# Combining the expert rows and the last layer norm: from TensorE and ScalarE sums to VectorE statistics with GpSimd's gain and bias

**Profile.** The page is one execution under the profiler, slowest core; times in us unless marked ns, Lnnn a source line. Parts: engine busy times, 40 slices in busy tenths (PEclk is TensorE's granted clock), DMA queues, the critical chain, the costliest instruction groups (busy, mean ns, idle before and its releaser), DMA issues.

```text
span 1224.5 us, 15230 instructions
## 1 busy us (share of the span) xinstructions
PE 1109.1 (91%) x5727; PEld 901.6 (74%) x5728; DVE 675.9 (55%) x957; ACT 476.9 (39%) x607; POOL 135.7 (11%) x125
## 2 busy tenths in 40 slices
PE   5899999999999997999899989829999999999844
PEld 1498889999999984566766668727888778777721
DVE  0499992211211214466736239664478887978628
ACT  1531222233222234211612000224468888877614
POOL 3000000000000000000002128500011121120130
PEclk9899999999999998999999999859999999999968
DMA  9744642222222621004411151423789999999743
GB/s 323 254 166 156 227 137 65 75 70 70 69 78 95 188 69 64 6 1 103 145 69 69 69 190 68 189 59 132 273 298 385 393 381 381 387 390 388 297 146 134
DMA packets 110891, 216.11 MB, mean 176 GB/s; under 512 B 3425, under 2 KB 44629, under 8 KB 110841
## 3 DMA queue, kind: packets, MB, share of 16 engines
q1 hardware_dynamic: 103661, 190.65, 44.0%
q0 software_dynamic: 4592, 15.40, 3.7%
q10 hardware_dynamic: 2592, 9.44, 1.9%
HBM read 193.92 MB, written 21.55 MB: 176 GB/s over the span
## 4 chain that ended last, share of the span: by engine, by line
PE 60%; DMA 15%; DVE 14%; ACT 5%; issue 4%; SPq 1%; POOL 0%; POOLq 0%; DVEq 0%; ACTq 0%
PE bank L959 14%; PE bank L960 13%; PE bank L961 13%; DMA z<-w_gate 12%; PE bank L1235 4%; DVE g_hl L1693 2%; PE bank L1110 2%; DVE z L1422 2%; PE bank L950 2%; ACT g_hl L845 2%; DMA r<-w_ada 2%; PE bank L1237 1%; PE bank L979 1%; DVE r L1516 1%; PE bank L1128 1%
## 5 line engine op out<-in xcount | busy, mean ns | idle before, releaser
L959 PE MATMUL bank<-hT_hi,w_hl 128*128 128x320 f32 x832 | 258.5, 311 | 1.1 <-DVE w_hl L1378 1.1
L960 PE MATMUL bank<-hT_lo,w_hl 128*128 128x320 f32 x832 | 257.0, 309 | 0.0
L961 PE MATMUL bank<-hT_hi,w_hl 128*128 128x320 f32 x832 | 255.2, 307 | 0.0
L959 PEld LDWEIGHTS bank<-hT_hi,w_hl 128*128 128x128 f32 x832 | 156.6, 188 | 7.3 <-issue 5.2
L961 PEld LDWEIGHTS bank<-hT_hi,w_hl 128*128 128x128 f32 x832 | 156.6, 188 | 0.0
L960 PEld LDWEIGHTS bank<-hT_lo,w_hl 128*128 128x128 f32 x832 | 156.3, 188 | 0.0
L1378 DVE TENSOR_TENSOR w_hl<-r,w_hl 128x1024 fp32r<-128x1024 f32 x52 | 63.5, 1222 | 138.4 <-ACT w_hl L674 138.2
L1693 DVE TENSOR_TENSOR g_hl<-z,g_hl 128x2048 fp32r<-128x2048 f32 x32 | 72.0, 2288 | 33.8 <-ACT g_hl L845 33.8
L674 ACT ACTIVATE w_hl<-r 128x1024 fp32r<-128x1024 f32 x52 | 54.8, 1055 | 80.3 <-PE bank L961 80.3
L1693 DVE TENSOR_TENSOR d_hl<-z,d_hl 128x2048 fp32r<-128x2048 f32 x32 | 71.9, 2288 | 22.0 <-ACT d_hl L845 21.1
L709 ACT ACTIVATE z<-bank,cols 128x320 f32<-128x320 f32 (+1 forms) x52 | 27.5, 529 | 126.6 <-PE bank L961 126.6
(11 more groups left out here) (324 smaller groups left out, 1981.8 us busy)
## 6 DMA issues: line engine op xcount, KB each, us to landing
z<-w_gate SPq DMA_DIRECT2D x16, 2048.0 KB, 12.4
z<-w_up SPq DMA_DIRECT2D x16, 2048.0 KB, 11.7
z<-w_down SPq DMA_DIRECT2D x16, 2048.0 KB, 12.3
r<-w_in SPq DMA_DIRECT2D x26, 1024.0 KB, 5.2
z<-w_ada SPq DMA_DIRECT2D x8, 2048.0 KB, 8.0
y_d<-r ACTq DMA_DIRECT2D x18, 512.0 KB, 6.6
r<-w_ada SPq DMA_DIRECT2D x3, 2048.0 KB, 15.1
y_d<-zeros SPq DMA_DIRECT2D x1, 4608.0 KB, 19.5
```

The costliest lines, as they stand in the source:

```text
L959: MM(dst, sta(0), mov(0), start=start, stop=False)
L960: MM(dst, sta(0), mov(1), start=False, stop=False)
L961: return MM(dst, sta(1), mov(0), start=False, stop=stop)
```

**Starting point.**

- time, median of 3 runs: 1229.13 us (1226.24 to 1230.33)
- the profiled execution's own time: 1226.24 us
- its span, first to last instruction: 1224.5 us
- PE (TensorE) busy: 1109.1 us (91%)
- DVE (VectorE) busy: 675.9 us (55%)
- ACT (ScalarE) busy: 476.9 us (39%)
- POOL (GpSimd) busy: 135.7 us (11%)
- DMA, mean over the span: 176 GB/s

**Computes.**

```python
def layer_norm(x, g, b):
    mu = jnp.mean(xf, axis=-1, keepdims=True)
    var = jnp.mean(jnp.square(xf - mu), axis=-1, keepdims=True)
    return (xf - mu) * lax.rsqrt(var + LN_EPS) * g + b
...
    x = layer_norm(ALPHA * x + gate1 * (merged @ w_out), ln1_g, ln1_b)
    h2 = x * (1 + scale2) + shift2
    for e in range(N_EXPERTS):
        a = silu(h2 @ w_gate[e]) * (h2 @ w_up[e])
        y = y + combine[..., e:e + 1] * (a @ w_down[e])     # two experts per token have a weight
    x = layer_norm(ALPHA * x + gate2 * y, ln2_g, ln2_b)
```

**Change tried.** The diagonal matrices and the matmuls at the end are gone, and so are ScalarE's two summing passes. ScalarE now multiplies the first gathered row by its weight (`y0`); VectorE adds the weighted second row, multiplies by `gate2`, adds the residual, and takes mean and variance with its batch-norm instructions; ScalarE takes the root; VectorE takes the reciprocal and the shift `-mean * rstd`; ScalarE applies both over the row; GpSimd then applies gain and bias to tiles 0 to 3 and VectorE to tile 4. The output is stored from `yg[t][0]`.

```diff
@@ sync
             for tt in range(NT):
-                sp.wait_ge(out_ready, tt + 1)
+                if tt < NT - 1:
+                    sp.wait_ge(out_ready, tt + 1)
+                else:
+                    sp.wait_ge(last_ready, 1)
...
-                sp.dma_start(dst, yg[tt][1]).then_inc(out_stored, 16)
+                sp.dma_start(dst, yg[tt][0]).then_inc(out_stored, 16)
@@ gpsimd, behind the ten gathers
+            pool.wait_ge(rows2_loaded, 64)
+            for tt in range(NT - 1):
+                pool.wait_ge(fin_norm, tt + 1)
+                then(nc.gpsimd.tensor_tensor(yg[tt][0], yg[tt][0], rows2[:, LN2G, :], ALU.mult))
+                nc.gpsimd.tensor_tensor(yg[tt][0], yg[tt][0], rows2[:, LN2B, :], ALU.add).then_inc(out_ready, 1)
@@ scalar
+            def first_row(tt):
+                act.wait_ge(yg_loaded[tt], 32)
+                A(yg[tt][0], yg[tt][0], ACT.Identity, scale=wtok[:, 0, tt:tt + 1], bias=zeros[:, 0:1]).then_inc(y0_ready, 1)
+
+            first_row(0)
             for tt in range(NT):
-                y = yg[tt][0]
-                act.wait_ge(fin_in, tt + 1)
-                then(A(fin_junk, y, ACT.Identity, scale=-1.0 / D, accum_out=fin_mean[:, tt:tt + 1]))
-                then(A(fin_junk, y, ACT.Square, bias=fin_mean[:, tt:tt + 1], accum_out=fin_sq[:, tt:tt + 1]))
-                A(rstd[:, tt:tt + 1], fin_sq[:, tt:tt + 1], ACT.Sqrt, scale=1.0 / D, bias=eps_col[:, 0:1]).then_inc(std_ready, 1)
+                if tt + 1 < NT:
+                    first_row(tt + 1)
+                act.wait_ge(var_ready, FIN_SEEN + tt + 1)
+                A(rstd[:, tt:tt + 1], rstd[:, tt:tt + 1], ACT.Sqrt).then_inc(std_ready, 1)
+                act.wait_ge(fin_scale, tt + 1)
+                A(yg[tt][0], yg[tt][0], ACT.Identity, scale=rstd[:, tt:tt + 1], bias=shift[:, tt:tt + 1]).then_inc(fin_norm, 1)
@@ tensor
-            pe.wait_ge(fin_diag, 2 * NT)
-            for tt in range(NT):
-                pe.wait_ge(yg_loaded[tt], 32)
-                if tt >= 2:
-                    pe.wait_ge(fin_scaled, tt - 1)
-                for n in range(2):
-                    for k in range(2):
-                        last = MM(bank[2 * (tt % 2) + n][:, :], fin_w[:, k * NT + tt, :], yg[tt][k][:, n * 512:(n + 1) * 512], start=(k == 0), stop=(k == 1))
-                last.then_inc(fin_mm, 1)
@@ vector
-            for k in range(2):
-                for tt in range(NT):
-                    V.tensor_scalar(fin_w[:, k * NT + tt, :], ident[:, :], wtok[:, k, tt:tt + 1], None, ALU.mult).then_inc(fin_diag, 1)
             dve.wait_ge(rows2_loaded, 64)
-
-            def combined(tt):
-
+            for tt in range(NT):
                 c = 0 if tt < NL else 1
-                y = yg[tt][0]
-                dve.wait_ge(fin_mm, tt + 1)
+                y0, y1 = yg[tt]
+
+                dve.wait_ge(yg_loaded[tt], 32)
+                dve.wait_ge(y0_ready, tt + 1)
+                then(V.scalar_tensor_tensor(out=y0, in0=y1, scalar=wtok[:, 1, tt:tt + 1], in1=y0, op0=ALU.mult, op1=ALU.add))
+                then(V.tensor_tensor(y0, y0, rows2[:, G2L + c, :], ALU.mult))
+                then(V.tensor_tensor(y0, y0, xr[:, tt, :], ALU.add))
                 for n in range(2):
-                    half = slice(n * 512, (n + 1) * 512)
-                    last = V.tensor_tensor(y[:, half], bank[2 * (tt % 2) + n][:, :], rows2[:, G2L + c, half], ALU.mult)
-                last.then_inc(fin_scaled, 1)
-                dve.wait_ge(fin_scaled, tt + 1)
-                V.tensor_tensor(y, y, xr[:, tt, :], ALU.add).then_inc(fin_in, 1)
-
-            combined(0)
-            for tt in range(NT):
-                if tt + 1 < NT:
-                    combined(tt + 1)
-                y, out = yg[tt]
+                    last = V.bn_stats(bn[:, n, :], y0[:, n * 512:(n + 1) * 512])
+                then(last)
+                then(V.bn_aggr(mv[:, tt, :], bn[:, 0:2, :]))
+                V.tensor_scalar_add(rstd[:, tt:tt + 1], mv[:, tt, 1:2], EPS).then_inc(var_ready, 1)
                 dve.wait_ge(std_ready, FIN_SEEN + tt + 1)
                 then(V.reciprocal(rstd[:, tt:tt + 1], rstd[:, tt:tt + 1]))
-                then(V.scalar_tensor_tensor(out=out, in0=y, scalar=fin_mean[:, tt:tt + 1], in1=rows2[:, LN2G, :], op0=ALU.add, op1=ALU.mult))
-                V.scalar_tensor_tensor(out=out, in0=out, scalar=rstd[:, tt:tt + 1], in1=rows2[:, LN2B, :], op0=ALU.mult, op1=ALU.add).then_inc(out_ready, 1)
+
+                V.tensor_scalar(shift[:, tt:tt + 1], mv[:, tt, 0:1], rstd[:, tt:tt + 1], -1.0, ALU.mult, ALU.mult).then_inc(fin_scale, 1)
+            dve.wait_ge(fin_norm, NT)
+            y0 = yg[NT - 1][0]
+            then(V.tensor_tensor(y0, y0, rows2[:, LN2G, :], ALU.mult))
+            V.tensor_tensor(y0, y0, rows2[:, LN2B, :], ALU.add).then_inc(last_ready, 1)
```

More of the change, by code:

```diff
@@ L197, in build @@
         yg = [[zf[:, (2 * t + k) * 1024:(2 * t + k + 1) * 1024] for k in range(2)] for t in range(NT)]
-        fin_w = zf[:, 23552:24832].rearrange("p (n q) -> p n q", q=P)
-        fin_junk = zf[:, 10240:11264]
         ident = sb("ident", [P, P])
@@ L226, in build @@
         rstd4 = rstd[:, :].rearrange("p (t h) -> p t h", h=H)
-        fin_mean = sb("fin_mean", [P, NT])
-        fin_sq = sb("fin_sq", [P, NT])
-        eps_col = sb("eps_col", [P, 1])
+        shift = sb("shift", [P, NT])
         wr_sb = sb("wr_sb", [P, KT, E])
@@ L375, in build @@
         yg_loaded = [sem(f"yg_loaded{t}") for t in range(NT)]
[L376 to L379, removed]
+        y0_ready = sem("y0_ready")
+        fin_scale = sem("fin_scale")
+        fin_norm = sem("fin_norm")
         out_ready = sem("out_ready")
+        last_ready = sem("last_ready")
         out_stored = sem("out_stored")
@@ L582, in _ @@
             nc.gpsimd.memset(wgate[:, :, :], 0.0).then_inc(pool_setup, 1)
-            then(nc.gpsimd.memset(eps_col[:, :], EPS))
             nc.gpsimd.memset(row_keep[:, :], 1.0).then_inc(pool_chain, 1)
```

**After the run.** Slower: a run takes 0.77% more time than it did.

The changed kernel takes 1238.95 us (median of 6, 1234.53 to 1239.36), against 1229.13 us before: the ratio is 1.0077, with a 95% interval of 1.0058 to 1.0096. It is slower by 9.8 us, less than one per cent but more than the spread of the runs behind the two medians. Sixteen further runs of the changed kernel took 1230.72 to 1242.33 us, with a median of 1238.2, so differences of under 1 us between medians say little.

What follows compares the result with a forecast made beforehand. The prediction took VectorE to pace the serial ending. Its terms, +1.8 us for VectorE's own work and +16.8 us for waits beside GpSimd, gave +18.6 us, perhaps one table load more: 1248.5 us, range 1243 to 1253.

Steps and rivals of the forecast that it cites:

- VectorE paces the ending: Serial ending, five tiles: VectorE sets the pace, starting about 5 us earlier, then needing about 6.2 us a tile.
- The sum without any disturbance: Ending without GpSimd interference: 31 us for five tiles plus final operations, ending at 1223.3, 1.8 us later than before.
- ScalarE's pass: Start of the ending: ScalarE scales the first row in about 1.06 us, so VectorE can begin near 1188.7.
- one more load of a ScalarE table: Added to the +18.6 us sum as a possible extra, perhaps one table load more, giving 1248.5 us.
- The two engines take turns: First layer norm: a VectorE operation took 3.31 us instead of 1.22 beside GpSimd's, as if the two took turns.
- Two operations held off in each tile: Four tiles: GpSimd's multiply delays VectorE's gate multiply, its add the residual add, 2.1 us each, about 17 us.
- The strongest counter-case: VectorE and GpSimd hardly disturb each other in SBUF; only +1.8 us is left, 1231 us; no separate chance given.

**Why the forecast had the direction right and the size wrong.**

**What the kernel lost its time to.** The changed kernel is 9.8 us slower (1238.95 against 1229.13 us, ratio 1.0077, 1.0058 to 1.0096). The main cause is that in each of four tiles VectorE's residual add waits for GpSimd's gain multiply: 3.25 us instead of 1.22, 8.1 us in all. With GpSimd's two operations left out, the add took 1.22 us again and the kernel 1230.96 us. The remaining 2.2 us of the 10.3 by which the ending grew in the trace come from the new order of work.

**VectorE paces the ending: right.** It was said that without the matmuls VectorE would start about 5 us earlier and then need about 6.2 us a tile. In the trace VectorE starts 1.4 us after the rows are there, where it had waited 5.9 for TensorE, and the tile that nothing disturbs takes 6.15 us. The sum without any disturbance was forecast as 1.8 us over the kernel before; with GpSimd's two operations left out it measured 2.4 us, and 2.2 us in the trace. ScalarE's pass was taken at 1.06 us and takes 1.24, once ahead of the first tile and once behind the last, which is about the difference in the trace. A further 0.8 us of the forecast stood for one more load of a ScalarE table. No run shows this term: the traces before and after have 27 such loads each, and the one in the new ending (1.28 us) ended 1.67 us before ScalarE had anything to do.

**The two engines take turns: right.** The forecast read it off one operation of the first layer norm that ended 1.1 us after GpSimd's. The runs show each side of it. With GpSimd's multiply begun 0.10 us ahead, it took 2.34 us and VectorE's multiply 3.33; with VectorE's begun 0.20 us ahead, VectorE's took 1.22 and GpSimd's 3.23. With VectorE's add in two halves, one input of each in PSUM, it took 1.28 us beside GpSimd's multiply, and the kernel 1232.12 us. This is what the Trainium skill says on its page "SBUF — State Buffer", section "Who interferes with whom": a VectorE instruction with two SBUF inputs contends with a GpSimd instruction that reads SBUF, one with at most one SBUF input does not (outside the modes that use both ports), and whoever issues first gets the pair of ports that the two share for the whole instruction. The traces agree in all three points, by the durations just given; the ports themselves show in no run.

**Two operations held off in each tile: wrong, and this is the step that failed.** The forecast counted 2.1 us for the gate multiply and 2.1 us for the residual add, 16.8 us in four tiles. It took GpSimd to start 1.1 us into VectorE's work on the next tile, just ahead of the gate multiply, which begins at 1.31. In the trace GpSimd starts at 1.51 in the second tile and at 1.44 in the others: ScalarE begins 0.12 us after VectorE, takes 1.24 us instead of 1.06, and GpSimd follows 0.08 to 0.15 us later. So the gate multiply goes first, and GpSimd waits for it; then only the residual add is held off. GpSimd's own add, in turn behind that, falls beside the statistics, which have one SBUF input and kept their 1.29 us. That is one wait in a tile and 8.1 us, not two and 16.8. When the gate multiply was made to start 0.10 us behind GpSimd's, both of VectorE's operations were held off (3.33 and 3.24 us) and the kernel took 1247.89 us. That this is so near to the forecast's 1248.5 is in part luck, as about 1.3 us of it are the wait that had to be added to get this order. The size of one wait was right (2.1 us forecast, 2.03 measured); their number hung on 0.1 to 0.2 us.

**The strongest counter-case** was that the engines would meet at other moments and only the 1.8 us would be left. In part it happened: at the gate multiply the engines met with VectorE ahead, and it was GpSimd that waited.

**What the offload was worth.** With gain and bias of all tiles on VectorE the kernel took 1239.94 us, 1.0 us more than with four tiles on GpSimd. By the traces the offload saves 9.6 us of VectorE's work (a tile takes 8.54 us with gain and bias on VectorE, 6.15 without them) and costs 8.1 us of its waiting.

**What to carry to other kernels.**

Before work goes to GpSimd beside a busy VectorE, list which of VectorE's operations read two inputs from SBUF: each can be held off for the rest of a GpSimd operation (2 us here, for one of 2.34), while those with one input in PSUM, and the statistics, were not here. Then place both engines' starts on one time line, with every hop between engines and its latency: moving one start by 0.2 to 0.3 us took this kernel from 1238.95 to 1247.89 us, about 1.3 us of it for the wait that was added, and a range that rests on so small a gap has to hold both orders. Where the order can't be had, an operand in PSUM, with the operation in halves, removed the wait (1232.12 us here, still above the kernel before); it needs the time of ScalarE to write it.

**What the runs showed of the hardware that was not expected.**

- One GpSimd gather issue is longer where it meets VectorE. The ten issues take 0.94 us each in the kernel before, where VectorE is idle. In the changed kernel the eighth takes 1.66 us:

```profile
1187.60 1.66 POOL L649 DMA_INDIRECT z<-y_d,slot_i  x1 [0.30 <-issue]
1189.56 0.95 POOL L649 DMA_INDIRECT z<-y_d,slot_i  x1 [0.30 <-issue]
```

  It ends 0.82 us after VectorE's weighted sum of 1187.16, which reads two inputs from SBUF, ends at 1188.44. With that sum reading PSUM, the gather issues beside it stayed at 0.94 us, and the one begun during the gate multiply took 1.77. The next one here (1189.56) has VectorE's add begin during it, and neither is longer. Earlier in the same kernel it shows as well: gather issues beside VectorE's operations over 128x2048 with both inputs in SBUF took 2.22 us (at 928.55), and 0.97 us beside one that reads PSUM (at 911.31). In the ending it cost nothing, as the later tiles' rows were there in time.
- ScalarE's pass over 128x1024 with a scale and a bias for each partition takes 1.24 us, the summing pass of the kernel before 1.06 and a readout of 0.19 us. The pass behind that one, over the squared deviations and with a bias for each partition alone, took 1.15 us. So each operand for each partition goes with 0.09 us more; the passes differ in other things too, and it was not tried by itself.
